# Normalised rows kept on the chip in place of two extra gather buffers

**Profile.** How to read it: one execution, slowest core, us unless ns; L and a number is a source line. 1 busy time by engine, 2 the same in 40 slices (tenths; PEclk the granted TensorE clock), 3 DMA queues, 4 the chain that set the end, 5 groups by cost and what they waited for, 6 DMA issues and landing times. The chain is left out here.

```text
span 3909.4 us, 54667 instructions
## 1 busy us (share of the span) xinstructions
PE 2869.6 (73%) x20366; PEld 1341.9 (34%) x20366; DVE 2584.4 (66%) x5804; ACT 1294.6 (33%) x3597; POOL 1378.3 (35%) x1190
## 2 busy tenths in 40 slices
PE   8899999785767676767676776778676758867564
PEld 3654554342323223322332243224322315421121
DVE  2441563489578848884987598668866876446954
ACT  1321111325243424343344324432433234422222
POOL 1000000344344424443433343444333455643453
PEclk9899999787878787787878787877787767767665
DMA  7645335899999999999999999999999999999998
GB/s 253 225 149 217 138 142 196 316 420 419 423 410 420 419 422 409 411 420 420 412 414 405 419 412 392 408 418 393 394 414 390 375 361 405 408 403 422 417 400 357
DMA packets 254825, 1431.65 MB, mean 366 GB/s; under 512 B 27520, under 2 KB 45456, under 8 KB 110304
## 3 DMA queue, kind: packets, MB, share of 16 engines
q0 software_dynamic: 163232, 1162.26, 72.9%
q1 hardware_dynamic: 91328, 265.89, 18.0%
HBM read 1373.21 MB, written 54.85 MB: 365 GB/s over the span
## 5 line engine op out<-in xcount | busy, mean ns | idle before, releaser
L1039 POOL DMA_INDIRECT pe_buf<-in_experts,pe_idx x1088 | 1291.1, 1187 | 2364.9 <-PE pe_psO L1465 1637.7
L2312 DVE CUSTOM_DVE_ANT_0 pe_buf<-pe_buf,pe_hnR 128x1024 f32<-128x1024 f32 x1088 | 1316.7, 1223 | 702.2 <-DMA pe_buf<-in_experts,pe_idx 673.4
L1465 PE MATMUL pe_psO<-pe_buf,pe_Z 128*32 128x256 f32 x8704 | 847.6, 486 | 649.6 <-ACT pe_Z L1744 619.7
L1738 ACT ACTIVATE pe_gelu<-pe_dot 128x1 f32<-128x1 f32 x1088 | 219.2, 201 | 1634.4 <-DVE pe_dot L2312 1586.0
L1465 PEld LDWEIGHTS pe_psO<-pe_buf,pe_Z 128*32 128x32 f32 x8704 | 213.7, 123 | 1316.6 <-ACT pe_Z L1744 1006.0
L1447 PE MATMUL pe_psH<-pe_hn,pe_pick 128*128 128x512 f32 x544 | 409.8, 845 | 44.8 <-ACT pe_hnR L1720 39.8
L1076 PE MATMUL ip_B<-ip_w,ip_xT 128*128 128x512 f32 (+1 forms) x1008 | 426.4, 575 | 5.6 <-DMA ip_w<-in_w_in 5.6
L1744 ACT ACTIVATE pe_Z<-pe_gl,pe_gelu 128x8 f32<-128x8 f32 x1088 | 327.3, 301 | 46.4 <-issue 3.3
L1411 PE MATMUL pe_B<-op_wkr,pe_mix 128*128 128x512 f32 (+1 forms) x576 | 270.7, 615 | 7.4 <-DMA op_wkr<-scratch_wk_rows 7.0
L1076 PEld LDWEIGHTS ip_B<-ip_w,ip_xT 128*128 128x128 f32 x1008 | 190.5, 194 | 204.7 <-issue 200.3
L1447 PEld LDWEIGHTS pe_psH<-pe_hn,pe_pick 128*128 128x128 f32 x544 | 107.4, 243 | 174.9 <-issue 92.3
(11 more groups left out here) (343 smaller groups left out, 3577.6 us busy)
## 6 DMA issues: line engine op xcount, KB each, us to landing
op_wkr<-scratch_wk_rows SPq DMA_DIRECT2D x36, 2048.0 KB
ip_w<-in_w_in SPq DMA_DIRECT2D x18, 2048.0 KB, 8.3
op_w<-in_w_out SPq DMA_DIRECT2D x9, 2560.0 KB
pe_buf<-in_experts,pe_idx POOLq DMA_INDIRECT x1088
op_w<-in_w_out SPq DMA_DIRECT2D x9, 1024.0 KB
ip_w<-in_peer_wq SPq DMA_DIRECT2D x4, 2048.0 KB, 10.1
scratch_wk_rows<-wk_wkc SPq DMA_DIRECT2D x16, 512.0 KB, 3.0
tm_ps<-scratch_moved_rows SPq DMA_DIRECT2D x8, 896.0 KB
```

What stands on the lines that cost most here:

```text
L1039: pool.indirect_dma_start(buf[b][:], None, T["experts"], bass.IndirectOffsetOnAxis(ap=idx[:, t % 2, h * NJ + j:h * NJ + j + 1], axis=0)).t ...
L1465: last = nc.tensor.matmul(psO[32 * x:32 * x + 32, j // 4, :], Z[:, n % NZ, 24 - 8 * turn:56 - 8 * turn], buf[home[n]][:, D + x * QUART:D + ...
L1738: nc.scalar.activation(gelu[:, col:col + 1], dot[:, col:col + 1], ACT.Gelu_apprx_tanh).then_inc(f["gelu_done"], 1)
L2312: nc.vector.tensor_tensor_reduce(buf[b][:, 0:D], buf[b][:, 0:D], hnR[:, n // PH % 2, :], 1.0, 0.0, ALU.mult, ALU.add, dot[:, n % (NBUF + E ...
```

**Timings so far.**

| what | value |
| --- | --- |
| time, median of 3 runs | 3914.06 us (3906.76 to 3920.62) |
| time of the profiled execution | 3911.12 us |
| its span in the profile | 3909.4 us |
| PE busy | 2869.6 us (73%) |
| DVE busy | 2584.4 us (66%) |
| ACT busy | 1294.6 us (33%) |
| POOL busy | 1378.3 us (35%) |
| moved by DMA | 1431.65 MB, 366 GB/s over the span |
| of it by the gathers' queue (and its kind) | 1162.26 MB |
| PE's granted clock, mean | 0.801 of full speed |

**Reference program.**

```python
h = x + mixed @ w_out
hn = rms_norm(h, ffn_norm)                    # the "normalised rows"
q = (hn @ wq).reshape(n, 8, 2, PEER_KD)       # 8 heads
s = einsum('thcd,hcnd->thcn', q, sub_keys)    # 128 scores for each half key
sv, si = top_k(s, 16)
bv, bi = top_k(all 256 sums of two halves, 16)
eidx = take_along_axis(cidx, bi)              # 16 experts per head and row
gate = softmax(bv)
act = gelu(einsum('thkd,td->thk', u_tab[eidx], hn))
h = h + einsum('thkd->td', gate * act, v_tab[eidx])
y = rms_norm(h, final_norm)
```

**Patch.** The normalised rows of tiles 0 to 4 are no longer stored to DRAM and loaded again. Tiles 0 and 4 are written by DVE straight into `hn`; tiles 1, 2 and 3 into the places of the keys and values of tiles 4, 6 and 7, which are not filled yet. PE transposes and repeats them from there. Tiles 5 to 8 go by DRAM as before. The tenth and eleventh gather buffer lay in the same places and are gone, so slot n always waits for the buffer of slot n - 9.

```diff
-EXTRA = 2
-EXTRA_UNTIL = (2 * 128 - 16, 4 * 128 - 16)
+HELD = 5
...
-    last, order, before = [-1] * (NBUF + EXTRA), [], []
+    last, order, before = [-1] * (NBUF), [], []
     for n in range(total):
-        free = [NBUF + i for i in range(EXTRA) if n < EXTRA_UNTIL[i]] + list(range(NBUF))
-        b = min(free, key=lambda i: last[i])
+        b = min(range(NBUF), key=lambda i: last[i])
...
+        held = [hn[:]] + [kv[:, t].rearrange("p a b -> p (a b)") for t in (4, 6, 7)] + [hn[:]]
+
+        def hn_of(t):
+            return held[t] if t < HELD else hn[:]
+
+        def normed(t):
+            return held[t] if t < HELD else op_hn[:]
...
                         if t in (4, 6):
-                            sp.wait_ge(f["v_used"], 1 + max(n for n in range(TOTAL) if home[n] == NBUF + t // 2 - 2))
+                            sp.wait_ge(f["hnR_done"], 2 * NJ * (t - 2))
...
                         sp.wait_ge(op["hn_ready"], t + 1)
-                        sp.dma_start(hn_rows[rows(t, R), :], op_hn[0:R]).then_inc(op["hn_stored"], 16)
+                        if t >= HELD:
+                            sp.dma_start(hn_rows[rows(t, R), :], op_hn[0:R]).then_inc(op["hn_stored"], 16)
...
-                        sp.wait_ge(op["hn_stored"], 16 * (t + 1))
+                        if t >= HELD:
+                            sp.wait_ge(op["hn_stored"], 16 * (t - HELD + 1))
...
-                    if t == 0 and k == 2:
-                        load_hn(0)
...
-                if t < LAST and k == 118:
+                if HELD <= t + 1 <= LAST and k == 118:
                     load_hn(t + 1)
...
                 if half == 0:
-                    pe.wait_ge(f["hn_in"], 16 * (t + 1))
+                    if t < HELD:
+                        pe.wait_ge(op["hn_ready"], t + 1)
+                    else:
+                        pe.wait_ge(f["hn_in"], 16 * (t - HELD + 1))
...
-                                 hn[:, half * 512:(half + 1) * 512], start=True, stop=True).then_inc(f["hnR_done"], 1)
+                                 hn_of(t)[:, half * 512:(half + 1) * 512], start=True, stop=True).then_inc(f["hnR_done"], 1)
...
-                        nc.vector.scalar_tensor_tensor(op_hn[0:R], op_h[0:R], st[0:R, 18:19], op_gf[0:R], ALU.mult,
+                        if t == HELD - 1:
+                            dve.wait_ge(f["hnR_done"], 2 * NJ)
+                        nc.vector.scalar_tensor_tensor(normed(t)[0:R], op_h[0:R], st[0:R, 18:19], op_gf[0:R], ALU.mult,
                                                        ALU.mult).then_inc(op["hn_ready"], 1)
```

More of the change, by code:

```diff
@@ L421, in peer @@
         idx = m.sb("idx", [P, 2, PH * NJ], U32)
-        dot = m.sb("dot", [P, NBUF + EXTRA])
-        gelu = m.sb("gelu", [P, NBUF + EXTRA])
+        dot = m.sb("dot", [P, NBUF])
+        gelu = m.sb("gelu", [P, NBUF])
         Z = m.sb("Z", [P, NZ, 56])
@@ L490, in peer @@
             kv = e.sb("kv", [P, PT, 2, H * P])
[L491 to L494, removed]
         with ExitStack() as early:
@@ L619, in peer @@
         dve_chain = m.sem("dve_chain")
-        gathered = [m.sem(f"gathered{b}") for b in range(NBUF + EXTRA)]
+        gathered = [m.sem(f"gathered{b}") for b in range(NBUF)]
         f = sems("fg", """hn_in y_in gy_in pick_ready hnR_done hnR_ready gl_ready dotted gelu_done Z_ready v_used out_taken
@@ L895, in load_hn @@
                 R = rows_of(t)
-                sp.wait_ge(op["hn_stored"], 16 * (t + 1))
-                if t:
-                    sp.wait_ge(f["hnR_done"], 2 * NJ * t)
+                sp.wait_ge(op["hn_stored"], 16 * (t - HELD + 1))
+                sp.wait_ge(f["hnR_done"], 2 * NJ * t)
                 sp.dma_start(hn[0:R, :], hn_rows[rows(t, R), :]).then_inc(f["hn_in"], 16)
@@ L1400, in project_out @@
                         for n in range(KD):
-                            last = nc.tensor.transpose(B[:, n // 4, n % 4 * P:n % 4 * P + R], op_hn[0:R, n * P:(n + 1) * P],
+                            last = nc.tensor.transpose(B[:, n // 4, n % 4 * P:n % 4 * P + R], normed(t)[0:R, n * P:(n + 1) * P],
                                                        ident[0:R, 0:R])
@@ L1735, in gate @@
             def gate(n):
-                col, h = n % (NBUF + EXTRA), slots[n][2]
+                col, h = n % (NBUF), slots[n][2]
                 act.wait_ge(f["dotted"], n + 1)
@@ L2312, in slot @@
                 nc.vector.tensor_tensor_reduce(buf[b][:, 0:D], buf[b][:, 0:D], hnR[:, n // PH % 2, :], 1.0, 0.0, ALU.mult,
-                                               ALU.add, dot[:, n % (NBUF + EXTRA):n % (NBUF + EXTRA) + 1]).then_inc(f["dotted"], 1)
+                                               ALU.add, dot[:, n % (NBUF):n % (NBUF) + 1]).then_inc(f["dotted"], 1)
                 if h == 6 and n - h + PH < TOTAL:
```

**After the run.** New time over old: 0.9985, so close to no change.

The kernel after the change took 3901.27 us in the median of 18 runs (3895.76 to 3907.84), beside 3907.52 us for the kernel before in as many (3897.7 to 3920.62). The ratio is 0.9985, with a 95% interval of 0.9978 to 0.9991: 6 us faster, between 3.5 and 8.6. (The 3914.06 us of the three runs that the prediction started from were some 6 us above the median of the larger sample.)

The account below looks back on a forecast made before the run. The prediction took the DMA engines to set the pace of the gather stream from 726.5 us to the end. From 3914 us it took 9 us for removed traffic and added 5 us for shallower buffering: 3910 us, range 3893 to 3934.

Parts of the forecast that it names:

- seven transfers in the stream, 8.8 us: In the gather stream from 726.5 us, seven removed stores and loads, 3.67 MB at 415 GB/s, save 8.8 us.
- the three transfers ahead of the first gather gain nothing: Store and load of tile 0 and store of tile 1 lie before the first gather; removing them saves nothing.
- the waits bring nothing more: PE waited only 1.4 us in all for the normalised rows, so removing those waits adds no gain.
- a sixth of the drop on the buffers: In second halves of tiles, 420, 411, 398 GB/s with 11, 10, 9 buffers; a sixth of that drop costs 5 us.
- The strongest form of the slower case: The whole rate drop in second halves of tiles is the buffers': 32 us lost, 3937 us; chance of slower 0.29.

**Why the prediction was right, and which of its terms was not.**

The forecast was 3910 us, 4 us less than the 3914.06 us known then. Measured were 3901.27 beside 3907.52 us, 6 us less (3.5 to 8.6), within the range of 3893 to 3934. It was a sum of two terms, of which one held and one was too large. The range was 41 us wide for a change of 6, so that the time lay in it says little; the steps are judged by the experiments. A change within 0.3% had been given a chance of 0.42, and the change was 0.15%.

**The main cause is the bytes.** In tiles 0 to 3 the stream of gathers is bound by the DMA engines: between 740 and 2200 us they missed only 4.5 us of their time before the change and 7.7 us after it. Each 0.524 MB that needn't be moved there moves the gathers behind it forward. With the transfers put back as bytes that no engine reads and that neither PE nor DVE waits for, the kernel after lost its gain (ratio to before 0.9999, interval 0.9991 to 1.0008), and with them put back three times it was 15 us slower than before.

**The step "seven transfers in the stream, 8.8 us"**: confirmed where it acts. In the last part of tiles 0 to 3, where they lay, the time fell from 339.2 to 330.2 us (means of two traces each), 9.0 us. The execution times show rather less of it, 6 and 7 us in two comparisons (ratios 0.9985 and 0.9981, the intervals 3.5 to 8.6 and 4 to 10.5 us). The seven transfers put back cost 5.5 us with an uncertainty of some 4, and 21 of them 21 us with one of some 6: 1.0 us each where 1.26 had been reckoned, which that does not exclude. Whether the whole gives less than 8.8 us, and where the rest goes, isn't settled. In tiles 4 and 5, where both kernels do the same work, the two traces of after took 760 and 759 us, those of before 760 and 752, that of after with the transfers put back once 750: differences of the size of what is sought, from single executions.

**The step "the three transfers ahead of the first gather gain nothing"**: the first gather was issued at 726.5 and 728.7 us in two traces of before, at 727.8 and 728.0 us in two of after. Nothing was gained.

**The step "the waits bring nothing more"**: held, as the transfers cost their time with no wait of PE or DVE attached. The 7.8 us to landing that were named beside PE's wait of 1.4 us were those of the stores alone; the loads that were put back took 15.1 us to land (median of four). The conclusion did not hang on it.

**The step that failed: "a sixth of the drop on the buffers", 5 us.** It was mis-sized. Giving up the two buffers alone, with all transfers kept, changed the time by 0.4 us (from 3 faster to 3.5 slower). This term is why a gain of only 4 us was forecast where 6 were measured; had the 8.8 us been put lower too, the forecast would have missed by more. Of the 9 us between 3910 and 3901 us, 6.5 come from starting at 3914.06 us and not at 3907.52.

The reading behind the term took 420, 411 and 398 GB/s in the second halves of tiles, under eleven, ten and nine buffers, as partly the work of depth. With nine buffers throughout, the same stretches moved 420, 412 and 409 GB/s. The first fall, from 420 to 411, goes with the tiles. The third number came again in a second trace of the kernel before (399), while the other kernels had 403 to 412 there with the same nine buffers, so it was not depth either; its cause is not known.

The strongest form of the slower case, 32 us, could have been doubted from the waits of the trace: DVE, which takes the gathers in, waited for them about as much in the time of eleven buffers (18% of the stretch from 740 to 1426 us, 125.8 us) as in that of nine (19% of that from 2170 to 2900 us, 135.6 us). A shortage of depth would be expected to raise the second over the first, though the work beside it differs. With nine buffers alone it waited 115.9 us in the first of these stretches, no more than with eleven.

What the two extra buffers did is seen in the gathers' time from issue to landing. From 740 to 1426 us, in a second trace of the kernel before (eleven buffers), then in the kernel with nine buffers alone:

```profile
DMA to landing us min/median/max: 16.7/23.8/39.5
...
DMA to landing us min/median/max: 6.6/17.4/32.7
```

At one gather every 2.9 us that is an estimated 8.2 gathers on their way with eleven buffers and 6.0 with nine. From 1426 to 2165 us, with ten buffers and with nine, the medians were 21.1 and 18.4 us. The difference is the buffers that were added: they stood in line for the DMA engines, which moved 420 GB/s either way. Both leave some 3 buffers for the dot product, the gate and the sum. In the kernel after, the median over the whole trace was 18.3 us, 6.3 on their way.

With seven buffers up to slot 496 and the transfers kept, the kernel was 11 us slower, all of the loss that the trace shows in tiles 2 and 3: the step from nine to seven costs, that from eleven (ten from slot 240) to nine hardly.

As for the ceiling, the Trainium skill (DMA: Bandwidth & Descriptors, "Where 436 GB/s comes from") puts the sixteen ports behind the DMA engines at 435 GB/s. The traces here lie just under it: at a share of 1.01 they move 420 GB/s, with eleven buffers as with nine. For transfers from and to DRAM the same section names a limit of about 358 GB/s for a core; this core moved 420, and the measurement decides.

**What to carry to other kernels.**

In a stream that the DMA engines bound, price a removed transfer by its bytes at the stream's own rate, and only if it lay inside the stream; expect at most that much of it in the total. Do not price depth by the rate of stages with different work: a rate that falls from stage to stage as depth falls proves nothing while both change together. Compare instead, over the same stretch, the time from issue to landing and the wait of the engine that takes the data in: if more buffers lengthen the first and leave the second as it is, they only stand in line. The time that the DMA engines miss is a weaker guide. It was 12.0 us with nine buffers alone and 10.4 us with seven, whose traces were 3 and 9 us longer than that of the kernel before. Buffers beyond those on their way and those in hand are space that can be spent on keeping data on the chip.

**What the runs showed of the hardware.**

What depth might still guard against is a spell of PE at its lower clock. In the kernel after, six steps of 10 us (busy us and instructions of PE, PEld, DVE, ACT and POOL, then PE's granted clock, the share of the DMA engines and GB/s):

```profile
1200.00:1210.00 10.00, 5.47 (x74) 1.98 (x66) 7.74 (x19) 3.07 (x12) 5.10 (x5) 0.86 1.01 420
1210.00:1220.00 10.00, 9.73 (x49) 4.84 (x50) 9.31 (x26) 2.40 (x8) 2.31 (x3) 0.50 1.02 418
1220.00:1230.00 10.00, 10.00 (x77) 6.94 (x78) 3.69 (x7) 2.56 (x9) 2.39 (x3) 0.50 1.01 421
1230.00:1240.00 10.00, 9.48 (x69) 5.49 (x66) 8.28 (x18) 1.60 (x5) 1.87 (x2) 0.50 0.92 369
1240.00:1250.00 10.00, 10.00 (x123) 5.97 (x122) 5.39 (x10) 3.81 (x12) 5.80 (x4) 0.94 0.65 234
1250.00:1260.00 10.00, 5.32 (x45) 1.59 (x42) 9.46 (x23) 1.78 (x6) 6.08 (x5) 0.83 1.01 413
```

and four of these steps in the kernel before:

```profile
1210.00:1220.00 10.00, 8.09 (x38) 4.01 (x42) 9.43 (x23) 2.98 (x10) 3.46 (x2) 0.50 1.02 417
1220.00:1230.00 10.00, 8.62 (x129) 5.85 (x126) 7.46 (x19) 2.77 (x9) 4.21 (x5) 0.99 1.01 420
1230.00:1240.00 10.00, 10.00 (x96) 5.64 (x96) 9.79 (x18) 3.75 (x11) 4.46 (x5) 1.00 1.01 418
1240.00:1250.00 10.00, 6.49 (x89) 3.82 (x87) 8.34 (x22) 2.94 (x9) 5.45 (x5) 0.88 1.02 422
```

In the kernel after, the granted clock of PE lay at 0.50, its lower level (1.2 GHz), for 30 us while PE was busy for nearly all of the time. The sums that set buffers free came late: GpSimd waited 19.0 us for them in these 30 us, 7 gathers went out where one every 2.9 us makes 10, and from 1240 us the share of the DMA engines fell to 0.65. Some 4.5 us were missed in this spell, of the 7.7 us in the whole; the second trace of the kernel after had no such spell there and still missed 7.4 us. In the kernel before the clock had risen again after 10 us, and nothing was missed. Nine buffers do not bring such a spell as such: the kernel after with the transfers put back once had nine too and no such spell between 740 and 2200 us, and missed 5.7 us. The same spell stood at the same place in the kernel with nine buffers alone, which had a second one:

```profile
1590.00:1600.00 10.00, 10.00 (x70) 6.01 (x70) 6.82 (x17) 3.17 (x11) 3.58 (x3) 0.50 1.01 420
1600.00:1610.00 10.00, 9.48 (x81) 6.26 (x80) 5.90 (x13) 0.50 (x2) 1.87 (x2) 0.50 1.01 414
1610.00:1620.00 10.00, 10.00 (x82) 5.01 (x83) 7.77 (x15) 4.95 (x15) 4.90 (x3) 0.82 0.71 274
```

and one in the kernel with the transfers three times:

```profile
1980.00:1990.00 10.00, 10.00 (x92) 7.13 (x88) 2.22 (x6) 1.85 (x8) 1.88 (x2) 0.50 1.00 413
1990.00:2000.00 10.00, 9.48 (x54) 4.52 (x50) 9.68 (x20) 2.59 (x8) 1.88 (x2) 0.50 0.72 266
2000.00:2010.00 10.00, 10.00 (x84) 5.52 (x78) 3.58 (x7) 2.67 (x9) 5.61 (x4) 0.71 0.75 279
```

Between 740 and 2200 us, these are the only four such spells in eight traces, each with the share down to 0.72 or less at its end, and none while more than nine buffers were in use; with seven buffers there was none either. Behind that time every kernel has nine, and the kernel before has such a spell too:

```profile
2700.00:2710.00 10.00, 10.00 (x62) 5.15 (x65) 9.46 (x22) 3.07 (x10) 2.69 (x2) 0.50 1.02 420
2710.00:2720.00 10.00, 10.00 (x92) 7.08 (x88) 2.19 (x6) 1.48 (x7) 1.88 (x2) 0.50 1.01 422
2720.00:2730.00 10.00, 9.48 (x60) 4.60 (x53) 9.68 (x20) 2.59 (x8) 2.27 (x3) 0.55 0.87 351
2730.00:2740.00 10.00, 9.22 (x128) 5.79 (x126) 5.22 (x15) 2.86 (x9) 6.48 (x6) 1.00 0.78 293
```

A spell need not cost: in the second trace of the kernel after, PE stood at 0.50 from 3300 to 3330 us, busy for 28.9 us, and the share fell only to 0.96 in the next step. All this is too little to say that depth prevents the loss, and it was not tried. Whether these spells spread the times of one kernel (3895.76 to 3907.84 us after) is not shown: the execution of the kernel after with the spell at 1210 us took 3901.23 us, the one without it 3901.90 us.

The Trainium skill (TensorE: Matmul & The Clock Gate, "What's actually happening") ties the lower level to a PE that has been idle and the higher to one that has been busy. The fall here agrees with it in part: in the 10 us ahead of the spell PE was busy for only 5.5 us (the first line above). But the clock then stayed low through 30 us in which the profile has PE busy for 29.2, so in this trace being busy did not bring it back at once; the measurement decides.
